# A gated attention block: the first stage laid out anew, with SV blocks from x before its norm

## The diff under test

The list of stage 1 is new up to the word s8, and nearly the same behind it; the warming matmuls `w20` and `w48` are gone. SV blocks 0 to 7 are computed from x times the gain (`xg`, by VectorE), and the norm of each token, summed by one-column matmuls (`t`), is given to Gelu as its scale. SV blocks 0 to 3, U units 0 to 3, SV blocks 4 to 7 and U units 4 and 5 run as groups, the inner dimension outermost. The first twelve units use six banks, and seven g32 buffers hold Gelu's results. The U and SV weights come in four loads each, issued when the first quarter of x is there; the second chunk's load waits for the third quarter of U, the third chunk's for the mixing weights.

```diff
-w16 x0.0 x0.1 n0 w20 s0 s1 s2 s3 r0 c0 x1.0 x1.1 c1 c2 w48 n1 u0 x2.0 u1 x2.1 u2 u3 s4 c3 bias n2 s5 m0 x3.0 s6 x3.1
-f1 s7 u4 n3 m1 x4.0 u5 u6 x4.1 f0 v0 u7 r1 v2 f2 n4 x5.0 m2 x5.1 v3 v1 c4 f3 n5 x6.0 x6.1 c5 m3 q1 k3 v4 n6 s8 m4 u8
-u9 m5 x7.0 x7.1 c6 s9 s10 f4 f6 n7 c7 u10 k6 v5 f5 q4 u11 f7 z s11 u12 cum r2 u13 off v7 c8 c9 s12 s13 m6 u14 a0 c10
-a1 c11 s14 s15 r3 a2 m7 v6 a3 k0 a4 a5 m8 k1 a6 a7 k7 a8 a9 c12 m9 a10 a11 k4 c13 q0 c14 c15 m10 m11 u15 k2 m12 m13 k5
+w16 g0 x0.0 x0.1 n0 t0 G0 s0 s1 s2 s3 U0 u0 u1 u2 u3 G4 g1 x1.0 x1.1 r0 n1 t1 f0 s4 s5 s6 c0 s7 c1 U4 u4 u5 u6 u7 x2.0
+bias v0 m0 c2 x2.1 v1 m1 c3 r1 n2 f1 x3.0 m2 c4 v2 f2 x3.1 m3 c5 n3 x4.0 m4 q1 c6 x4.1 m5 v3 f3 c7 n4 m6 x5.0 k3 x5.1 m7
+n5 x6.0 x6.1 v4 n6 s8 u8 u9 x7.0 x7.1 s9 s10 f4 f6 n7 u10 k6 v5 f5 q4 u11 f7 z s11 u12 cum r2 u13 off v7 c8 c9 s12 s13 u14 a0 c10
+a1 c11 s14 s15 r3 a2 v6 a3 k0 a4 a5 m8 k1 a6 a7 k7 a8 a9 c12 m9 a10 a11 k4 c13 q0 c14 c15 m10 m11 u15 k2 m12 m13 k5
...
-    unit_bank = lambda item: 2 + unit_no[item] % 4
+    bank_of = lambda n: 2 + n % 6 if n < 12 else 2 + n % 4
...
+            def token_sums(pos):
+                w.wait_ge(a_sq, 4 * pos + 4)
+                for b in range(4):
+                    c0 = 784 + 4 * pos + b
+                    for kc in range(8):
+                        ins = e.matmul(pss[:, c0:c0 + 1], sq[:, kc * 512 + b * 128:kc * 512 + (b + 1) * 128], onesb[:, 0:1], start=kc == 0, stop=kc == 7)
+                ins.then_inc(p_tok, 1)
...
+            def sv_group(first):
+                for kc in range(8):
+                    w.wait_ge(d_WSV[kc // 2], 16)
+                    w.wait_ge(v_xg, 2 * first + kc + 1)
+                    for b in range(4):
+                        item = ("s", first + b)
+                        w.wait_ge(a_unit, bank_free(item))
+                        ins = e.matmul(ps(unit_bank(item)), xg[first // 4][:, kc * 512 + b * 128:kc * 512 + (b + 1) * 128], WSV[:, kc * 512:(kc + 1) * 512],
+                                       start=kc == 0, stop=kc == 7)
+                        if kc == 7:
+                            ins.then_inc(p_unit, 1)
+            def u_group(first, n):
...
+                    w.wait_ge(v_h, 8 * OWN_POS[I] + kc + 1)
...
             def squares(pos, hf):
                 hi = 2 * pos + hf
-                if pos == 0:
+                w.wait_ge(p_norm, pos)
+                w.wait_ge(p_tok, min(pos, 2))
+                if pos < 2:
...
+            def token_rstd(pos):
+                sl = slice(4 * pos, 4 * pos + 4)
+                w.wait_ge(p_tok, pos + 1)
+                e.activation(out=tokT[:, sl], in_=pss[:, 784 + 4 * pos:788 + 4 * pos], func=AF.Ln, scale=1.0, bias=epsT[:, 0:1]).then_inc(a_tln, 1)
+                w.wait_ge(a_tln, pos + 1)
+                e.activation(out=rtok[:, sl], in_=tokT[:, sl], func=AF.Exp, scale=-0.5).then_inc(a_tok, 1)
...
+                    e.activation(out=g32[g32_slot(item[1])][:], in_=ps(bank), func=AF.Gelu, scale=rtok[:, item[1]:item[1] + 1] if item[1] < 8 else 1.0).then_inc(a_unit, 1)
...
+            def xg_piece(pos, kc):
+                w.wait_ge(d_xq[4 * pos + kc // 2], 16)
+                w.wait_ge(d_gains, 16)
+                e.tensor_scalar(xg[pos][:, kc * 512:(kc + 1) * 512], xbuf[2 * pos + kc // 4][:, kc % 4 * 512:(kc % 4 + 1) * 512], g1(kc), None, ALU.mult, ALU.bypass).then_inc(v_xg, 1)
...
-            w.wait_ge(d_xq[2], 16)
-            for i in range(2):
-                load(WSV[:, i * 2048:(i + 1) * 2048], wproj_d[1, :, i * 2048:(i + 1) * 2048], d_WSV[i])
-            w.wait_ge(d_x[2], 16)
-            for i in range(2):
-                load(WU[:, i * 2048:(i + 1) * 2048], wproj_d[0, :, i * 2048:(i + 1) * 2048], d_WU[i])
+            w.wait_ge(d_xq[0], 16)
+            for i in range(4):
+                load(WSV[:, i * 1024:(i + 1) * 1024], wproj_d[1, :, i * 1024:(i + 1) * 1024], d_WSV[i])
+            for i in range(4):
+                load(WU[:, i * 1024:(i + 1) * 1024], wproj_d[0, :, i * 1024:(i + 1) * 1024], d_WU[i])
+            w.wait_ge(d_xq[5], 16)
+            load(wf[:], wf_d[:, :], d_wf)
             load(wsTb[:], wsT_d[:, :], d_wsTb)
+            load(Wp[0][0][:], wpair_d[0, 0], d_Wp[0][0])
...
-            w.wait_ge(d_WSV[0], 16)
+            w.wait_ge(d_WU[2], 16)
             xload(2)
             xload(3)
+            e.dma_start(out=lng[:], in_=lnv_d[0:1, :].broadcast_to([128, 512])).then_inc(d_lng, 16)
+            w.wait_ge(d_wsTb, 16)
             e.dma_start(out=bsT[:], in_=bsgu_d[:, :]).then_inc(d_bsT, 16)
             e.dma_start(out=lnbT[:], in_=lnbT_d[:, :]).then_inc(d_lnbT, 16)
-            e.dma_start(out=lng[:], in_=lnv_d[0:1, :].broadcast_to([128, 512])).then_inc(d_lng, 16)
-            w.wait_ge(d_WU[0], 16)
             xload(4)
             xload(5)
             xload(6)
```

More of the change, by code:

```diff
@@ L145, in v_units_for, with unit_bank, bank_free @@
         return max(unit_no[("v", CHUNKS.index(c + h))] for c in range(I + 1) for h in (0, 4)) + 1
-    unit_bank = lambda item: 2 + unit_no[item] % 4
+    bank_of = lambda n: 2 + n % 6 if n < 12 else 2 + n % 4
+    def unit_bank(item):
+        return bank_of(unit_no[item])
+    def bank_free(item):
+        n = unit_no[item]
+        return max([m + 1 for m in range(n) if bank_of(m) == bank_of(n)] + [0])
+    g32_slot = lambda blk: blk if blk < 7 else (blk - 7) % 4
+    g32_free = lambda blk: 0 if blk < 7 else max(m + 1 for m in range(blk) if g32_slot(m) == g32_slot(blk))
     groups = attention_groups()
@@ L215, in build @@
         rc4 = [palloc("rc4%d" % i, 4, F32) for i in range(2)]
+        tokT = palloc("tokT", 8, F32)
+        rtok = palloc("rtok", 8, F32)
         st6 = [palloc("st6%d" % i, 8, F32) for i in range(2)]
@@ L243, in build @@
         sq = at("sq", 8 * 512, BF16, OFF_C1 + 24 * KB)
-        g32 = [at("g32_%d" % i, 512, F32, OFF_YN + 2 * KB * i) for i in range(4)]
+        xg = [at("xg%d" % i, 8 * 512, BF16, OFF_C0 + 8 * KB * i) for i in range(2)]
+        g32 = [at("g32_%d" % i, 512, F32, OFF_YN + 2 * KB * i if i < 4 else OFF_W + 6 * KB + 2 * KB * (i - 4)) for i in range(7)]
         stmp = [at("stmp%d" % i, 512, F32, OFF_PT + 2 * KB * (i + 1)) for i in range(2)] + [at("stmp%d" % (2 + i), 512, F32, OFF_B + 2 * KB * i) for i in range(2)]
@@ L313, in build @@
         d_Wp = [[sem("d_Wp%d%d" % (i, j)) for j in range(3)] for i in range(2)]
-        d_WU, d_WSV = [[sem("d_%s%d" % (n, i)) for i in range(2)] for n in ("WU", "WSV")]
+        d_WU, d_WSV = [[sem("d_%s%d" % (n, i)) for i in range(4)] for n in ("WU", "WSV")]
         d_x = [sem("d_x%d" % i) for i in range(5)]
-        d_xq = [sem("d_xq%d" % i) for i in range(4)]
+        d_xq = [sem("d_xq%d" % i) for i in range(8)]
         d_gone = sem("d_gone")
@@ L325, in build @@
         d_out = [sem("d_out%d" % i) for i in range(8)]
+        p_tok, a_tln, a_tok, v_xg = [sem(n) for n in ("p_tok", "a_tln", "a_tok", "v_xg")]
         p_norm, p_unit, p_f, p_cum, p_tot, p_off, p_bias, p_aug, p_mix, p_s, p_pv, p_fill, p_turn = [
@@ L346, in norm1 @@
                 for kc in range(8):
-                    w.wait_ge(a_sq, kc // 2 + 1 if pos == 0 else 2 * pos + 3 + kc // 4)
+                    w.wait_ge(a_sq, 4 * pos + kc // 2 + 1 if pos < 2 else 2 * pos + 5 + kc // 4)
                     ins = e.matmul(ps(0), onesb[:], sq[:, kc * 512:(kc + 1) * 512], start=kc == 0, stop=kc == 7)
                 ins.then_inc(p_norm, 1)
+            def token_sums(pos):
[5 more added lines that the diff above has]
+                ins.then_inc(p_tok, 1)
             def project(bank, kind, wt, ch, kcs, first_pos=None):
@@ L365, in f_unit @@
                 w.wait_ge(d_wf, 16)
+                w.wait_ge(a_tln, 2)
                 for b in range(4):
@@ L382, in u_unit @@
                 for kc in range(8):
-                    w.wait_ge(d_WU[kc // 4], 16)
+                    w.wait_ge(d_WU[kc // 2], 16)
                     w.wait_ge(v_h, 8 * OWN_POS[I] + kc + 1)
@@ L390, in bias @@
                 w.wait_ge(g_ws, 1)
+                w.wait_ge(a_unit, 12)
                 for g in range(8):
@@ L432, in aug @@
                 ins.then_inc(p_aug, 1)
-            def first_sv_units():
+            def sv_group(first):
                 for kc in range(8):
[L437 to L440, removed]
+                    w.wait_ge(d_WSV[kc // 2], 16)
+                    w.wait_ge(v_xg, 2 * first + kc + 1)
[7 more added lines that the diff above has]
+            def u_group(first, n):
+                I = first // 4
+                for kc in range(8):
+                    w.wait_ge(d_WU[kc // 2], 16)
+                    w.wait_ge(v_h, 8 * OWN_POS[I] + kc + 1)
+                    for cc in range(n):
+                        item = ("u", first + cc)
+                        w.wait_ge(a_unit, bank_free(item))
+                        ins = e.matmul(ps(unit_bank(item)), WU[:, kc * 512 + cc * 128:kc * 512 + (cc + 1) * 128], hch(4 + I, kc), start=kc == 0, stop=kc == 7)
```

(61 more changed lines are left out.)

3 lines of the change are left out of this document (1 added, 2 removed).

## The computation

```python
h = rmsnorm(x, norm1_g)                  # x * rsqrt(mean(x*x) + eps) * g
p = h @ w_in                             # columns: q | k | v | f | u | sv | gates
logf = log_sigmoid(f_logit + b_f)
y_a = forgetting_attention(q, k, v, logf) @ w_a
v_ = layernorm(gelu(sv), ln_v_g, ln_v_b) # over the 512 columns of a token
y_b = (gelu(u) * (w_s @ v_ + b_s)) @ w_b # w_s mixes inside windows of 128 tokens
x = x + (sigmoid(g_a) * y_a + sigmoid(g_b) * y_b) @ w_o
x = x + square(relu(rmsnorm(x, norm2_g) @ w_up)) @ w_down
out = rmsnorm(x, normf_g)
```

## The kernel as it stood

| what | before |
|---|---|
| time, median of 3 runs | 1164.67 us (1163.21 to 1166.25) |
| span of the profiled execution, slowest core | 1153.1 us |
| spans of the 8 cores | 1149.8 to 1153.1 us |
| TensorE busy | 1116.6 us, 97% of the span |
| ScalarE busy | 561.5 us, 49% |
| VectorE busy | 468.0 us, 41% |
| GpSimd busy | 279.4 us, 24% |

### Its profile

The page is one execution under the profiler, slowest core; times in us unless marked ns, Lnnn a source line. Parts: engine busy times, 40 slices in busy tenths (PEclk is TensorE's granted clock), DMA queues, the critical chain, the costliest instruction groups (busy, mean ns, idle before and its releaser), DMA issues.

```text
span 1153.1 us, 22663 instructions; the slowest of 8 cores (1149.8 to 1153.1 us)
## 1 busy us (share of the span) xinstructions
PE 1116.6 (97%) x8153; PEld 583.6 (51%) x8288; DVE 468.0 (41%) x741; ACT 561.5 (49%) x743; POOL 279.4 (24%) x371
## 2 busy tenths in 40 slices
PE   7999999999999999999999999999999999999996
PEld 2465556666666665544444444444444444444442
DVE  2488553333333322152222564444444333331335
ACT  2897688888888889832222332111111111113332
POOL 1223351020011020052222004333333333333220
PEclk8999999999999999999999999999999999999998
DMA  7965021010010040093000824121111112130114
GB/s 184 254 208 115 1 55 21 2 35 2 3 34 2 2 84 1 2 165 83 1 1 1 218 84 73 37 38 37 37 37 38 37 38 46 28 63 12 73 74 146
DMA packets 19947, 68.35 MB, mean 59 GB/s; under 512 B 3056, under 2 KB 3216, under 8 KB 15632
## 3 DMA queue, kind: packets, MB, share of 16 engines
q0 software_dynamic: 6736, 31.51, 15.4%
q1 hardware_dynamic: 12816, 35.36, 9.6%
q10 hardware_dynamic: 288, 0.03, 0.0%
HBM read 89.27 MB, written 8.98 MB: 85 GB/s over the span
## 4 chain that ended last, share of the span: by engine, by line
PE 88%; ACT 3%; DVE 3%; issue 2%; DMA 2%; POOL 1%; DVEq 0%; SPq 0%; ACTq 0%; POOLq 0%
PE pss L670 19%; PE pss L689 19%; PE pss L461 10%; PE pss L361 6%; PE pss L523 5%; PE pss L654 5%; PE pss L358 4%; PE pss L620 4%; PE pss L615 4%; PE pss L579 2%; PE pss L574 2%; PE pss L547 2%; PE pss L385 2%; PE pss L638 1%; PE pss L377 1%
## 5 line engine op out<-in xcount | busy, mean ns | idle before, releaser
L1090 DVE TENSOR_TENSOR x1T<-pss,x1T 128x512 f32<-128x512 f32 x224 | 154.3, 691 | 262.9 <-PE pss L689 241.4
L768 ACT ACTIVATE PT<-pss 128x1024 bf16<-128x1024 f32 x224 | 225.1, 1024 | 37.6 <-PE pss L461 25.7
L689 PE MATMUL pss<-aT,fdn 128*128 128x512 bf16 x1003 | 224.5, 379 | 1.9 <-DVE x1T L1090 0.8
L862 ACT ACTIVATE rl<-pss 128x512 f32<-128x512 f32 x128 | 76.4, 597 | 306.6 <-PE pss L670 305.2
L670 PE MATMUL pss<-h2T,fup 128*128 128x512 bf16 x1003 | 224.5, 379 | 1.1
L1214 POOL TENSOR_TENSOR aT<-rl 128x512 bf16<-128x512 f32 x128 | 134.2, 1049 | 260.8 <-ACT rl L862 260.8
L689 PEld LDWEIGHTS pss<-aT,fdn 128*128 128x128 bf16 x1024 | 100.1, 98 | 121.9 <-issue 1.2
L670 PEld LDWEIGHTS pss<-h2T,fup 128*128 128x128 bf16 x1024 | 100.3, 98 | 120.8
L523 PEld LDWEIGHTS pss<-V,PT 128*128 128x128 bf16 x2176 | 107.1, 97 | 63.1 <-issue 4.6
L523 PE MATMUL pss<-V,PT 128*128 128x65 bf16 x2176 | 118.3, 193 | 2.8 <-POOL PT L1162 1.7
L1162 POOL TENSOR_SCALAR_AFFINE_SELECT PT<-PT 128x128 bf16<-128x128 bf16 x128 | 37.5, 297 | 276.3 <-ACT PT L768 244.5
(11 more groups left out here) (152 smaller groups left out, 1176.0 us busy)
## 6 DMA issues: line engine op xcount, KB each, us to landing
xbuf<-xprev SPq DMA_DIRECT2D x8, 1024.0 KB, 8.6
xres<-xown SPq DMA_DIRECT2D x32, 256.0 KB, 5.3
fup<-w_up POOLq DMA_DIRECT2D x8, 1024.0 KB, 8.7
fdn<-w_down POOLq DMA_DIRECT2D x8, 1024.0 KB, 9.1
out<-ostg SPq DMA_DIRECT2D x32, 256.0 KB, 2.1
xbuf<-xown SPq DMA_DIRECT2D x6, 1024.0 KB, 7.5
Wb<-wmrg POOLq DMA_DIRECT2D x8, 768.0 KB, 14.0
Wp<-wpair POOLq DMA_DIRECT2D x12, 256.0 KB, 8.4
```

What stands on the lines that cost most here:

```text
L689: ins = e.matmul(ps(4 + dc % 4), fdn[e8 % 2][:, fc * 1024 + dc * 128:fc * 1024 + (dc + 1) * 128], aT[n % 4][:, fc * 512:(fc + 1) * 512], s ...
L768: e.activation(out=PT[k % 4][:, :], in_=ps(sb, 2), func=AF.Exp, scale=0.125).then_inc(a_e, 1)
L862: e.activation(out=rl[n % 2][:, fc * 512:(fc + 1) * 512], in_=ps(fc), func=AF.Relu, scale=1.0).then_inc(a_rl, 1)
L1090: e.tensor_tensor(xsl(dc, I), ps(4 + dc % 4), xsl(dc, I), ALU.add).then_inc(v_dn, 1)
```

## On the chip

The changed kernel took 1182.94 us (median of 4 runs, 1180.8 to 1185.15) against 1165.46 us: a loss of 17.5 us.

What follows compares the result with a forecast made beforehand. Loads bind the kernel first where the change acts, then from about 41 us TensorE, ScalarE close behind. Two Gelu runs of 2.07 us plus 1 to 2 us for earlier squares gave 5 to 6 us: 1159 us, range 1151 to 1166.

Steps and rivals of the forecast that it cites:

- Units moved into idle time: Head of stage 1: early SV and U units take one to two groups of 7.07 us from behind 41 us.
- The last chunk follows the freeing of its buffers, and later loads start later: Loads of x: the last, 10.49 us, still waits for its buffers; later chunks' loads may start later, behind the mixing weights.
- I expect the order behind it to run 5 to 6 us ahead: Behind the head of stage 1: work runs 5 to 6 us ahead, and attention and MLP simply start earlier.
- eight Gelus taken out of it: ScalarE's full stretch: two runs of four Gelus, 2.07 us each, leave it.
- The other term: Second chunk of x: its earlier squares give an estimated 1 to 2 us.
- The other side: The slower outcome, about 1170 us, chance 0.13: early weights delay x while TensorE, no longer warmed, runs at a lower clock.
- late loads: Part of the slower case: early weights hold up the first x and the third chunk comes 5 us later.
- a low clock: Part of the slower case: TensorE, no longer warmed, runs at a lower clock; no separate size given.

Runs made afterwards that it cites:

- a third order: The changed kernel with earlier loads and a position's squares right behind the norm of the one before, each norm ahead of the previous position's v unit: 1.0127 of before.
- half of the change in that order: The changed kernel with only SV blocks 0 to 3 and U units 0 to 3 early, then the list of the kernel before: 1.0045 of before.
- half of the change and earlier loads: The kernel with SV blocks 0 to 3 and U units 0 to 3 early and the order of before, forget, mixing and third-chunk loads issued earlier: 1.0021 of before.

## Looking back

### Why the prediction was wrong

The prediction said 1159 us, faster; measured were 1182.94 us, 1.0146 of before. **The main cause is the order of the words behind the head of stage 1, which makes each position's norm wait for work that itself needs the norm before.** With the order of the kernel before and all early units of the change left in place (the loads issued earlier, GpSimd's clearing of rows two norms later), the kernel took 0.9994 of before. The changed order stood at 1.0146, and a third order with the same earlier loads at 1.0127.

- **Units moved into idle time: right.** Forecast were one to two groups of 7 us out of the stretch behind 41 us. Twelve units instead of four were through by 41.74 us, and the sums by token cost 1.98 us where 2 us were estimated.
- **The last chunk follows the freeing of its buffers, and later loads start later: right.** The third chunk was issued at 40.78 us instead of 37.36, the last one's load began at 105.77 us instead of 89.17.
- **"I expect the order behind it to run 5 to 6 us ahead": the step that failed.** Measured, the first exponential of attention starts 17.3 us later. The prediction took the stretch behind 41 us for paced by how much TensorE and ScalarE have to do, since both were nearly always busy, and counted eight Gelus taken out of it (some 4 us) as time gained. It read the new list for what it holds and not for what stands ahead of what. The pace is set by the chain of norms: x, square, sum, rsqrt, h, buffer free, next x. ScalarE was relieved as forecast (21.78 of 30 us busy, was 28.09), and its first square of position 2 still ran at 56.08 us, behind the Gelu of U unit 7, not at 45.13 us. The square of the second half of position 3 then waited for the copy of a v unit, and the sums of position 4 stood behind another v unit on TensorE. From the second chunk's norm to the fifth's, one step after the other, it took 20.5, 13.7 and 12.9 us, where before took 12.1, 10.2 and 11.3 us. From the last norm to the first exponential of attention it takes 52 us in both, so early SV and U units shift nothing there. The other term, 1 to 2 us for the second chunk's earlier squares, did not come either: on the profiled cores those squares ended at 39.47 us instead of 40.36, but their sums stood behind SV blocks 4 to 7 in TensorE's order until 41.56 us, and the second chunk's norm came 3.2 us later. The Trainium skill, page "TensorE: Matmul & The Clock Gate", section "Architectural detail: the array is 16× 32×32, not 1× 128×128", says that ScalarE and VectorE take their instructions strictly in order; the trace agrees, with a square whose x had landed at 48.76 us and which starts at 56.08 us, 0.5 us after the start of the Gelu ahead of it, on whose data it doesn't depend.
- **The other side was named with a time of 1170 us, by late loads and a low clock: too small, and without the order.** Of these the clock was a part: with filler matmuls put into TensorE's idle time of the changed kernel the ratio fell to 1.0108, 0.38 of the 1.46 percentage points lost, with intervals that just meet, and before without its 68 warming matmuls took 1.0022. It was not the main part: at a granted clock of 0.92 from 60 to 105 us the kernel with the fillers took 1.0108, and the kernel with the order of before and all early units, at the same 0.92, took 0.9994. Earlier loads brought nothing while the order was slow: with the third chunk issued at 30.29 us the changed kernel took 1.0149. Late loads were seen only once the order of before was back: with half of the change in that order the third chunk's second half was there at 55.05 us, and with earlier loads at 51.62 us. The times, 1.0045 and 1.0021 of before, have overlapping intervals, so this part is not shown in the time itself.

The Trainium skill, page "Perfetto Trace Analysis", section "Optimization Strategies" of DMA performance, sets as the general goal to keep the matmul engine as busy as possible, and, where it idles, to work on the engines that hold up the critical path. Here the second half is what the runs bear out, and the first is no measure of the time: the kernel before, without its warming matmuls, had TensorE busy for 55.0 of the 55 us from 45 to 100 us (median of the cores) and was slower than the kernel with the order of before and all early units, where it was busy for 47.3 us.

How the loss divides between the squares behind Gelus, the squares behind v copies and the sums behind v units was not run apart. That the 0.2% left with half of the change and earlier loads is the missing warming is possible from the 1.0022 above, and not shown. The step from the second chunk's norm to the third's is 12.7 us or more in every kernel without warming, where before took 12.1 us. Of two kernels without warming, the one with the order of before and all early units (0.9994, interval 0.9981 to 1.0008) is faster than the kernel before without its warming matmuls (1.0022, interval 1.001 to 1.0033): early units and earlier loads together gave about 0.28 points, roughly what the missing warming costs.

### What to carry to other kernels

Where nearly every engine is busy, ask for the chain that passes through all of them, and measure the time from one link to the next: work taken off a busy engine is worth time only if a link comes sooner. When a list that several engines walk is laid out anew, go through it once for each engine and look at what stands ahead of each link: an independent step put behind one that waits makes it wait too. Changing the contents of a stage and its order in one go hides both; here the new contents, without the warming, came to nothing measurable (0.9994), and in the new order the kernel lost 1.5%.

### What the runs showed of the hardware

TensorE's granted clock fell to its half level (1.2 GHz) behind sparse stretches in the middle of stage 1: in the changed kernel eight matmuls of 512 columns took 3.57 us at 86.98 us, at a granted clock of 0.50 after a v unit that came in pieces, and 1.89 us at full clock. There was also a stretch in between: in the kernel without its warming matmuls the granted clock was 0.81 from 50 to 60 us, between the two levels, with TensorE busy for 9.81 of the 10 us, and the same eight matmuls took 2.27 us. And with half of the change in the order of before, the third chunk's load issued 12.5 us sooner (31.70 against 44.21 us) was there only 3.4 us sooner, while the DMA engines were busy for 0.94 of the time from 20 to 40 us and 0.91 from 40 to 50 us.
